# Decay exponentials kept in their PSUM bank: a hybrid SSD and convolution block on eight cores

**Profiler page.** How to read it: one execution, slowest core, us unless ns; L and a number is a source line. 1 busy time by engine, 2 the same in 40 slices (tenths; PEclk the granted TensorE clock), 3 DMA queues, 4 the chain that set the end, 5 groups by cost and what they waited for, 6 DMA issues and landing times. The chain is left out here.

```text
span 1256.9 us, 19999 instructions; the slowest of 8 cores (1232.7 to 1256.9 us)
## 1 busy us (share of the span) xinstructions
PE 954.8 (76%) x6250; PEld 485.8 (39%) x6250; DVE 724.2 (58%) x1441; ACT 479.8 (38%) x646; POOL 504.6 (40%) x505
## 2 busy tenths in 40 slices
PE   1786989878788788687846698897653878888863
PEld 1343545333344334344425455473521233333321
DVE  3667866436647756648644635444242347777775
ACT  3553544333444544444320160624324323333222
POOL 5433612002525544536300040503223647777744
PEclk9897999997999999999867899898877889999986
DMA  9665210000000000254164111011732952221001
GB/s 216 138 140 113 69 34 12 0 5 2 17 5 19 19 4 18 33 90 65 32 91 100 27 34 33 18 36 31 104 54 69 241 136 84 84 84 51 34 34 67
DMA packets 98446, 76.80 MB, mean 61 GB/s; under 512 B 60518, under 2 KB 87398, under 8 KB 98344
## 3 DMA queue, kind: packets, MB, share of 16 engines
q1 hardware_dynamic: 75672, 55.73, 16.2%
q0 software_dynamic: 21520, 19.74, 11.2%
q10 hardware_dynamic: 1152, 0.06, 0.1%
HBM read 78.20 MB, written 17.04 MB: 76 GB/s over the span
## 5 line engine op out<-in xcount | busy, mean ns | idle before, releaser
L1060 PE MATMUL bank<-hT_s,W_s 128*128 128x512 bf16 x512 | 132.6, 406 | 35.3 <-DVE raw_s L507 25.0
L1485 POOL TENSOR_TENSOR nn_s<-nn_s,CL_s 128x1024 f32<-128x1024 f32 x16 | 37.7, 2355 | 233.1 <-DVE nn_s L1556 233.1
L1073 PE MATMUL bank<-raw_s,diag_s 128*128 128x512 bf16 x352 | 95.0, 394 | 27.6 <-ACT x_c_s L857 14.9
L507 DVE CAST raw_s<-bank 128x512 bf16<-128x512 f32 x88 | 61.4, 697 | 80.6 <-PE bank L1060 80.6
L857 ACT ACTIVATE x_c_s<-bank,c4b_s 128x512 bf16<-128x512 f32 x78 | 53.7, 689 | 129.3 <-PE bank L1073 129.1
L1684 PE MATMUL bank<-Wcg_s,hT_s 128*128 128x512 bf16 x256 | 68.9, 418 | 40.9 <-ACT gy_s L1611 40.9
L1649 PE MATMUL bank<-hT_s,W_s 128*128 128x512 bf16 x384 | 93.6, 394 | 6.4 <-PEq L92 6.4
L1670 PE MATMUL bank<-W_s,ut_s 128*128 128x128 bf16 x1024 | 72.8, 234 | 29.6 <-DMA ut_s<-U_dram 17.2
L1060 PEld LDWEIGHTS bank<-hT_s,W_s 128*128 128x128 bf16 x512 | 49.3, 102 | 101.7 <-issue 57.9
L1670 PEld LDWEIGHTS bank<-W_s,ut_s 128*128 128x128 bf16 x1024 | 68.0, 106 | 32.9 <-issue 31.0
L2035 PE MATMUL bank<-W_s,hT_s 128*128 128x512 bf16 x256 | 71.5, 430 | 6.8 <-PEq L92 3.6
(11 more groups left out here) (269 smaller groups left out, 2127.2 us busy)
## 6 DMA issues: line engine op xcount, KB each, us to landing
xin_s<-xa SPq DMA_DIRECT2D x32, 512.0 KB, 7.1
xr_s<-xa SPq DMA_DIRECT2D x16, 512.0 KB, 8.3
out<-h_s SPq DMA_DIRECT2D x16, 512.0 KB, 3.4
ut_s<-U_dram SPq DMA_DIRECT2D x32, 136.0 KB, 3.6
YS_dram<-xn_s SPq DMA_DIRECT2D x16, 256.0 KB, 2.8
W_s<-w_in POOLq DMA_DIRECT2D x4, 1024.0 KB, 13.3
W_s<-w_out POOLq DMA_DIRECT2D x2, 2048.0 KB, 24.6
ys_s<-YS_dram SPq DMA_DIRECT2D x8, 512.0 KB, 6.8
```

Source lines behind the costliest of these rows:

```text
L507: e.tensor_copy(out=raw[n % 3][:, 3:515], in_=g.PS[0][:, :]).then_inc(raw_ok, 1)
L1060: ins = e.matmul(g.PS[0][:, :], lhsT=w, rhs=g.hT[:, q % 4, k, :], start=(k == 0), stop=(k == 7))
L1073: ins = e.matmul(g.PS[1][:, :], lhsT=diag4[:, m, k, :], rhs=raw[n % 3][:, k:k + 512], start=(k == 0), stop=(k == 3))
```

**Starting point.**

| what | value |
|---|---|
| time, median of 3 runs | 1255.94 us (1254.38 to 1257.09) |
| the profiled execution's own time | 1258.43 us |
| its span (slowest core) | 1256.9 us |
| busy over the span | TensorE 954.8 us, VectorE 724.2 us, ScalarE 479.8 us, GpSimd 504.6 us |
| busy in 280 to 610 us | TensorE 265.20 us, VectorE 210.40 us, ScalarE 143.38 us, GpSimd 157.00 us |
| the 64 products of `mt` (line 619) | 62.2 us busy, 1011 ns on average, 24.1 us of idle time ahead of them |

**Task.**

```python
a_cs = jnp.cumsum(adt, axis=-1)
seg = a_cs[..., :, None] - a_cs[..., None, :]
ldec = jnp.exp(jnp.where(causal, seg, -jnp.inf))       # 128 x 128 per head and chunk
cb = jnp.einsum('bclgn,bcsgn->bcgls', cc, bc)          # 128 x 128 per group and chunk
y_diag = jnp.einsum('bcgjls,bcsgjp->bclgjp', cb[:, :, :, None] * ldec, xdt)
decay_states = jnp.exp(a_cs[..., -1:] - a_cs)
states = jnp.einsum('bclgn,bcgjl,bclgjp->bcgjpn', bc, decay_states, xdt)
...                                                     # scan over the chunks gives prev
y_off = jnp.einsum('bclgn,bcgjpn,bcgjl->bclgjp', cc, prev, jnp.exp(a_cs))
return (y_diag + y_off).reshape(bsz, l, g, j, p)
```

**Change tried.** The exponential is no longer written to one of three SBUF buffers (`lq`) but back into the PSUM bank that it reads, and the product reads it there. ScalarE no longer waits for a free buffer. A segment product may overwrite the bank only after the product on VectorE, so `segm` waits for `mt_ok` where it waited for `lq_ok`, and so does `y_off` of the first chunk of each pair.

```diff
@@ phase_ssd @@
-    lq = [big[:, 4, 0:512], big[:, 4, 512:1024], big[:, 5, 0:512]]
@@ dve, mt @@
-            e.tensor_tensor(out=MT[c % 2][:, 4 * qq:4 * qq + 4, :], in0=lq[n % 3].rearrange("p (a b) -> p a b", a=4),
+            e.tensor_tensor(out=MT[c % 2][:, 4 * qq:4 * qq + 4, :], in0=g.PS[4 + n % 2][:, :].rearrange("p (a b) -> p a b", a=4),
                             in1=cbm[c % 2][:, (qq // 2) * 128:(qq // 2) * 128 + 128].unsqueeze(1).to_broadcast([128, 4, 128]),
                             op=ALU.mult).then_inc(mt_ok, 1)
@@ act, exps @@
             e.wait_ge(seg, n + 1)
-            if n >= 3:
-                e.wait_ge(mt_ok, n - 2)
-            else:
-                e.wait_ge(xn_ok, 32)
-            e.activation(out=lq[n % 3], in_=g.PS[4 + n % 2][:, :], func=AF.Exp).then_inc(lq_ok, 1)
+            e.activation(out=g.PS[4 + n % 2][:, :], in_=g.PS[4 + n % 2][:, :], func=AF.Exp).then_inc(lq_ok, 1)
@@ pe, segm @@
             if n >= 2:
-                e.wait_ge(lq_ok, n - 1)
+                e.wait_ge(mt_ok, n - 1)
@@ pe, y_off @@
             if mi % 2 == 0:
-                e.wait_ge(lq_ok, 4 * (mi + 2))
+                e.wait_ge(mt_ok, 4 * (mi + 2))
             else:
                 e.wait_ge(sadd, 2 * (mi + 1))
```

**Outcome.** The edit cost 0.91% of the run time.

The changed kernel takes 1267.03 us (median of 5 runs, 1264.05 to 1271.02). Timed beside the kernel before, its ratio is 1.0091, with a 95% interval of 1.006 to 1.0123: slower by 0.9%, about 11 us. The page after is that of core 1, with a span of 1265.5 us (the page before is that of core 7); its lines are numbered a few lower than before.

The account below looks back on a forecast made before the run. Main SSD slots bound by in-order engines exchanging PSUM banks, neither TensorE nor VectorE full. Gain 10 us, bank waits cost 5 us: -5 us, or -6 with smaller waits; forecast 1250 us, between 1240 and 1260.

Parts of the forecast that it names:

- The product would lose its stretch, about 21 us of VectorE time: Main SSD slots, VectorE: 64 products fall from 1011 to 683 ns each, removing about 21 us of VectorE time.
- Half of that, 10 us, would be gained: Main SSD slots: about half of the VectorE time removed stands ahead of something TensorE awaits, so 10 us gained.
- ScalarE would pay 4 us: ScalarE's 64 exponentials, bank to bank instead of into SBUF, take 62 ns more each: 4 us, mostly beside other work.
- The wait at the state product would cost half a microsecond to a microsecond in each of eight halves, 5 us: After a pair of chunks, the state product also waits for the last of eight VectorE products: 5 us lost over eight half slots.
- The segment product would hardly notice: Behind a projection of 1.89 us, the next segment product hardly notices banks held for two exponentials and two products, 1.29 us.
- The strongest way to the other side: TensorE loses 1.5 to 2 us at eight state-product waits, again in last slot; stretched products off path: about 1264 us; slower 0.26.

**Why the prediction was wrong.**

The forecast was 1250 us, faster; measured were 1267 us, 0.9% slower than before. The main cause is that TensorE, which runs its program in order, now stands before the state product (`y_off`) until VectorE has ended the last decay product of the pair of chunks, and so for everything that stands ahead of that product on VectorE: 16.8 us in the eight half slots. With that one wait put into the kernel before, and nothing else, the time was 1289.6 us, 2.5% more. With both waits of the change put in, and the exponentials left in SBUF, it was 2.6% more; keeping the exponentials in PSUM took back more than half of that. The wait ate what the product gained in the first three slots: half slots 2 to 6 took 234.2 us before, 236.1 us after, and 223.6 us once the products were moved ahead of the rest on VectorE. The net loss lies mostly in the last slot, whose two half slots grew from 31.2 and 24.1 us to 35.5 and 27.2 us.

- *The product would lose its stretch, about 21 us of VectorE time.* Right: 62.2 us became 41.7 us, 20.5 less, and no product took over 693 ns. The Trainium skill says why, on the page SBUF — State Buffer, section Who interferes with whom: an operation of VectorE with two inputs in SBUF contends with a GpSimd instruction that reads SBUF, for a port pair that is an exclusive lock; one with at most one SBUF input, outside the modes that use two ports, does not contend. The trace agrees for the product: with two SBUF inputs its longest took 7,893 ns, with one 693 ns.
- *Half of that, 10 us, would be gained.* The change as it was made did not collect it. With the products moved ahead of VectorE's other work in the first three slots, and the last slot left in SBUF, the changed banks gave 1245.3 us, 1.1% faster than before (ratio 0.9893, 0.9847 to 0.9939); the main stretch was 10.9 us shorter. That this is close to the forecast 10 us is partly luck, for it is another kernel: 48 of the 64 products, in another order. The order without the banks cost 1.5% (1277.8 us), so the gain needs both. In the change as it was made, part of the freed time went to the next victims. The subtraction of 128x64 elements in the cumulative sums, 970 ns on average before, took 2764 ns after, three times, and it stands ahead of the products that TensorE awaits; and 35 copies of 128x3 elements took 10.3 us instead of 6.7.

```profile
L564 DVE TENSOR_TENSOR ex_in_s<-ex_in_s 128x64 f32<-128x64 f32 x3 | 2.9, 970 | 0.3
```

```profile
L563 DVE TENSOR_TENSOR ex_in_s<-ex_in_s 128x64 f32<-128x64 f32 x3 | 8.3, 2764 | 0.3
```

  (VectorE's groups, first of the kernel before, then of the changed one, 280 to 625 us: count x, then busy us, mean ns | idle before.)
- *ScalarE would pay 4 us.* Wrong in sign, and without weight: the exponential took 580 ns into the bank, 596 into SBUF. The forecast had taken the price of another activation, a tanh with a bias, 658 ns. The Trainium skill's page ScalarE: Activation LUTs, section Step-by-step: what each stage is for, says that ScalarE writes PSUM faster than SBUF; here the trace agrees, by 16 ns.
- *The wait at the state product would cost half a microsecond to a microsecond in each of eight halves, 5 us.* This is the step that failed. It counted one product beyond one exponential. It did not read what stands ahead of that product in VectorE's program: in every second half of the first three slots the cumulative sums, in the last slot a gated unit. The waits were 0.65, 4.32, 0.20, 2.98, 0.20, 6.14, 1.28 and 1.07 us, 16.8 us in sum, and 13.4 us of them in the three halves with the cumulative sums. By an estimate from the shortest subtraction and cast there, about 9 us of these 13.4 are GpSimd's hold on those two. With the products moved ahead of the cumulative sums and of the first gated unit, and nothing else changed, 16.8 us became 4.3 us and the time 1260.3 us, level with the kernel before, which took 1259.9 us beside it.
- *The segment product would hardly notice.* Right behind projections. In the last slot, which has none, it waited too: 4.0 of its 4.4 us stand there. With that slot alone put back to SBUF and to its old waits the time was 1262.6 us (ratio 1.0027, 0.9998 to 1.0055), and its two halves took 32.1 and 23.2 us instead of 35.5 and 27.2.
- *The clock was left out of the sum.* TensorE's idle time over the main slots did not grow, 61.9 us before and 59.9 us after on the mean of the cores, while the convolution no longer waits 14 us for ScalarE. But the same matmuls kept it busy 269.6 us instead of 259.4, at a granted clock of 0.917 instead of 0.954. So by the rows the 8 us lost there are TensorE's busy time, not its idle time. One such fall follows the long stand: idle from 338 to 341 us, then 0.61 of the clock in the next 3 us. That the waits lower it is shown by the kernels: with both waits alone put into the kernel before the clock was 0.871 (busy 281.7 us). Which wait brings which fall stays open: a stand of 3.0 us had no fall behind it, and with the last slot free of the new waits the clock still fell there on four cores of eight.

The strongest way to the other side that the prediction named, 1.5 to 2 us lost at each such wait and again in the last slot, while the stretched products were off the path, gave 1264 us, close to 1267. It came true in part: the waits and the last slot did cost. But the waits ran from 0.2 to 6.1 us, and the products were not off the path, as the 10.9 us show, so the closeness of the number is partly luck.

**What to carry to other kernels.**

Where a buffer is held longer, look up what stands ahead of the new last reader in its engine's program, and what can stretch that, not only how long the reader takes: the wait of an in-order TensorE is the whole queue. Moving this operand of VectorE from SBUF to PSUM did free it from GpSimd, but the bank is then held until VectorE is done, so the two belong together with a change of order: here +0.9% alone, -1.1% with it and with the last slot left in SBUF. And a sum of waits is not a time: here TensorE's idle sum fell by 2 us and the kernel lost 8 us in the same stretch, at a lower clock. The longest stand does not tell the clock either: with both waits alone TensorE never stood longer than 4.0 us at a time on seven of the eight cores, against 6.1 us before, and the clock was the lowest of all, 0.871.

**What was not expected of the hardware.**

- When the product left, GpSimd's work blocked another operation for longer: a subtraction of 128x64 elements in SBUF took up to 5.12 us, at most 1.34 us before. A cast of 64x128 elements with one SBUF input took 1.93 us in both kernels, ending with GpSimd's operation, where it takes 0.21 us undisturbed.
- Two sets of cores in one run took the same 225 matmuls of a half slot in 24.38 us and 30.02 us of TensorE's busy time, at 1.00 and 0.80 of the clock.
- Moving the stretched products up without changing their operand cost 1.5%: with a stretch of up to 7.4 us ahead, what stands behind such a product matters.
